# Moving the attention steps of a two-layer encoder kernel to earlier points of its written-out schedule

## The chip, the core and the metric

The kernel runs on one NeuronCore of a Trainium2 chip. The metric is the device time of one execution in microseconds (us). Its engines work side by side, each through its own program in order: TensorE (PE in the profile, with its weight loads as PEld), VectorE (DVE), ScalarE (ACT), and SyncE (SP), which here only starts transfers. They wait for one another through semaphores.

## The reference

Two layers (DEPTH 2) over 512 tokens of width 1024, and a last RMSNorm. Each layer normalises its input, projects it by one wide matrix and runs three mixers beside each other: A, a sliding-window attention with sinks; B, a gated linear attention; C, a latent attention over all earlier chunks. Each mixer's output is multiplied by a SiLU gate and projected back to 1024 columns, the three are merged by sigmoid gates, and an output projection is added to the input:

```python
h = rmsnorm(x, norm_g)
(qa, ka, va, ga, qb, kb, vb, ab, gb, cq, ckv, kr, gc, mg) = split_cols(h @ w_in)
ya = swa_sink_attention(qa, ka, va, a_sinks) * jax.nn.silu(ga)
za = ya @ w_oa
...
yc = mla_attention(q_nope, q_rope, k_nope, k_rope, v_c) * jax.nn.silu(gc)
zc = yc @ w_oc
m = jax.nn.sigmoid(mg).reshape(B, S, N_BRANCH, D_MODEL)
y = m[:, :, 0] * za + m[:, :, 1] * zb + m[:, :, 2] * zc
return x + y @ w_out
```

In A each chunk of 64 tokens sees its own chunk and the one before; in C, worked in blocks of 128 queries, it sees all chunks up to its own. Everything is float32.

## The kernel before

**Pieces and quarters.** All weights of a layer are packed into 77 pieces of 128 x 1024 numbers, taken in order. SP fetches a piece into one of three buffers `raw` (line 567), ACT writes its rounded high part `w_hi` (line 925), DVE the rest `w_lo` (line 1225), and PE multiplies by both: three matmuls stand for one product (line 660). A piece has 24 matmuls in most cases, and the schedule cuts it into four quarters of six. A result lies in one of three PSUM banks (`ring`) until DVE has read it: for a gate piece that is line 1547.

**The order.** `make_schedule` writes one list of steps, and PE, ACT and DVE each go through this same list and do their own part of each step. So a step's place in the list is its place in the program of each of the three engines, and an engine that waits in one step does nothing of the later ones. Between the quarters of the gate and output pieces, `spread` puts the steps of the attention: its first number says how many quarters have gone by since the stretch began (for A that is piece 30, the first output piece of B; for C piece 51, the third output piece of A).

**One attention group.** For A there are four query tiles, in two groups of two; for C there are five sets. The steps are:

- `score`: PE writes scores into the four banks `nat`, DVE takes the maxima, ACT the exponentials into `prob`, which lie in `work` and `bank_a`.
- `divide`: DVE (in C also ACT) divides by the sums.
- `turn`: DVE transposes blocks of 32 x 32 from `prob` into `blocks`, which is part of `work` (line 1516).
- `send`: sixteen transfers of 64 KB carry the blocks to a buffer `turned`, twelve started by SP and four by ACT (function `place_blocks`, line 504). They wait for `blocks_set`, the end of the turns. In SP's program their place is found by `make_sends`: ahead of the fetch of some piece. The next group's `turn` on DVE waits until all sixteen have landed (line 1508), as it writes the same `blocks`.
- `value`: PE multiplies the turned probabilities with the values. It waits until all sixteen transfers of its group have landed (`turned_placed`, lines 889, 893 and 901) and, as all values but one go into the one bank `aux`, until DVE has read the result before (`o_read`, lines 888, 894 and 900).
- DVE multiplies the result with the gate into `y_pre` (line 1240; it is in the step `value`, or `gate_a` where `values_a` has done two tiles at once); `y_hi` (ACT, line 1171) and `y_lo` (DVE, line 1526) split it into the input of the output projection.

The output projection of A (from piece 49) waits for its last `y_lo`, that of C (from piece 65) likewise.

The two lines of `value_a` and its like that bear on the change are these waits of PE:

```python
pe.wait_ge(o_read.sem, o_read.at(layer, i))                              # line 888
pe.wait_ge(turned_placed.sem, turned_placed.at(layer, 16 * TURN_PARTS))  # line 889
```

Of the kernel before, what the change touches and what calls it, by code (L numbers as in the profile page):

```python
# [26 lines left out]
TT = S // P  # L27
# [19 lines left out]
PUKV, PUQ = 46, 47  # L47
# [61 lines left out]
def make_schedule():  # L109
# [3 lines left out]
    def piece(*ps):  # L113
        for p in ps:
            for q in range(4):
                todo.append(("quarter", 4 * p + q))
# [92 lines left out]
    def spread(events):  # L209
# [10 lines left out]
        (29, ("divide_a", 0), ("turn_a", 0)),  # L220
        (32, ("divide_a", 1), ("turn_a", 1)),
        (34, ("send", 0), ("score_a", 1)),
        (41, ("divide_a", 2)),
        (44, ("value_a", 0)),
        (45, ("y_hi", 0), ("turn_a", 2)),
        (46, ("y_lo", 0), ("divide_a", 3), ("turn_a", 3)),
        (47, ("value_a", 1)),
        (48, ("send", 1), ("y_hi", 1)),
        (49, ("y_lo", 1)),
        (56, ("values_a", 2), ("gate_a", 2)),  # L230
        (57, ("y_hi", 2)),
        (58, ("y_lo", 2), ("gate_a", 3)),
        (59, ("y_hi", 3)),
        (60, ("y_lo", 3))))
    last_gate = todo.pop()
    piece(PUKV)
    todo.append(last_gate)
# [17 lines left out]
        (30, ("y_hi", TT + 1)),  # L255
        (31, ("y_lo", TT + 1)),
        (32, ("divide_c", 3)),
        (34, ("turn_c", 3)),
        (35, ("value_c", 2), ("send", 5), ("score_c", 4)),
        (36, ("y_hi", TT + 2)),  # L260
        (38, ("y_lo", TT + 2)),
        (40, ("divide_c", 4)),
        (43, ("turn_c", 4)),
        (44, ("send", 6), ("value_c", 3)),
        (45, ("turn_x", 0)),
        (47, ("turn_x", 1)),
        (52, ("value_c", 4)),
        (53, ("y_hi", 2 * TT - 1)),
        (55, ("y_lo", 2 * TT - 1))))
    piece(*range(PO[2], PO[2] + 4), *range(PW, PW + KT - 1))  # L270
    for q in range(4):
        step(("quarter", 4 * (PIECES - 1) + q), ("split_x", 2 * q), ("split_x", 2 * q + 1))
# [1 line left out]


SCHEDULE = make_schedule()


# [37 lines left out]
def build_hybrid_trunk(nc, x_t, pieces, params, alpha, tables, consts, final_g, out, k_rope_dram):  # L316
    with ExitStack() as ctx:
        def sb(name, shape, dt=F32):
            return ctx.enter_context(nc.sbuf_tensor(name, shape, dt))
# [13 lines left out]
        y_hi = sb("y_hi", [P, BR, S], F32R)  # L333
        y_lo = sb("y_lo", [P, BR, S], F32R)
# [165 lines left out]
        def place_blocks(engine, group, part):  # L500

            i, j = divmod(part, 4)
            dst = turned[group if group < 2 else 2 - group % 2]
            engine.dma_start(dst[32 * j:32 * j + 32, S * i:S * i + S],
                             work[32 * i:32 * i + 32, 3 + j, :]).then_inc(turned_placed.sem, 16)

        @block.sync
        def _(sp):
            for j in range(KT):
                sp.dma_start(xt[:, j, :], x_t[:, j, :]).then_inc(x_loaded[j].sem, 16)  # L510
                if j == 2:
                    for n in range(2, 4):
                        p, cols = HEADS[n]
# [9 lines left out]
            for n in range(RAW + 1, DEPTH * PIECES):  # L523
                layer, p = divmod(n - RAW, PIECES)
                if p in (PQA[1] + 3, PQA[3] + 3):

                    pair = (PQA[1] + 3, PQA[3] + 3).index(p)
                    sp.wait_ge(rope_out.sem, rope_out.at(layer, 6 + 2 * pair))
                    for hh in range(GROUP):
                        for half in range(2):  # L530
                            sp.dma_start(q_a[64 * pair + 32 * half:64 * pair + 32 * half + 32, hh, :],
                                         work[32 * hh:32 * hh + 32, 4 + half, :]).then_inc(q_placed.sem, 16)
                elif p == PUKV + 3:

                    sp.wait_ge(k_rope_saved.sem, k_rope_saved.at(layer, 16))
                    sp.wait_ge(read_done.sem, read_done.at(layer, 4))
                    for a in range(GROUP):
                        sp.dma_start(k_r[32 * a:32 * a + 32, :], k_rope_dram).then_inc(k_rope_placed.sem, 16)
                elif p == PUQ + 4:

                    sp.wait_ge(rope_out.sem, rope_out.at(layer, 10))
                    for g, half, a in ((g, half, a) for g in range(2) for half in range(2) for a in range(GROUP)):
                        sp.dma_start(q_r[32 * a + 16 * half:32 * a + 16 * half + 16, g, :],
                                     work[64 * g + 16 * a:64 * g + 16 * a + 16, 2 * half, :]).then_inc(q_rope_placed.sem, 16)
                for group in SENDS.get(p, ()):

                    sp.wait_ge(blocks_set.sem, blocks_set.at(layer, 4 * group + 4))
                    if group < 2:
                        sp.wait_ge(read_done.sem, read_done.at(layer, 4))
                    elif group > 2:  # L550
                        sp.wait_ge(value_done.sem, value_done.at(layer, TT + group - 3))
                    for n_part in range(SP_PARTS):
                        place_blocks(sp, group, n_part)
                if layer == DEPTH - 1 and PW <= p < PW + 4:

                    m = p - PW
                    sp.wait_ge(x_turned.sem, KT)
                    sp.wait_ge(value_done.sem, value_done.at(layer, TT + n_sets))
                    for b in range(4):
                        sp.dma_start(x_rows[32 * m:32 * m + 32, :, 256 * b:256 * b + 256],  # L560
                                     bank_a[32 * b:32 * b + 32, 1024 * m:1024 * m + 1024].rearrange("p (t d) -> p t d", t=TT)
                                     ).then_inc(rows_placed.sem, 16)
                if layer == DEPTH - 1 and p == PW + 4:
                    sp.wait_ge(merge_lo.sem, merge_lo.at(layer, KT))
                    sp.dma_start(gain, final_g).then_inc(gain_loaded.sem, 16)
                sp.wait_ge(lo_split.sem, n - RAW + 1)
                sp.dma_start(raw[:, n % RAW, :], pieces[n]).then_inc(raw_loaded[n % RAW].sem, 16)
# [1206 lines left out]
```

## Time and profile before

| | us |
|---|---|
| median of 3 runs | 936.71 (936.59 to 937.13) |
| profiled execution, whole | 937.13 |
| its span in the trace | 935.3 |
| PE busy in it | 927.3 |
| DVE busy | 594.3 |
| ACT busy | 387.1 |

The span is the time from the first to the last instruction of the trace; the profiled execution is 1.8 us longer than that. Matmuls overlap in the pipeline and each is shown longer than the distance to the next one, so how densely PE works is read from the distances between the starts of its matmuls.

### The profile page before, as it was taken

The numbers are of one execution on the slowest core, as the hardware profiler recorded it, in microseconds if no ns is written. First come the engines' busy times: TensorE is split into PE (matmuls) and PEld (weight loads), VectorE is DVE, ScalarE is ACT, GpSimd is POOL, SyncE is SP. The second block draws the span as 40 slices with busy tenths as digits, with TensorE's granted clock in tenths as the row PEclk, the third lists the DMA queues.
The fourth block names the chain that finished last, engine by engine and source line by source line (L and its number), as shares of the span: only waits on it lengthen the run. The fifth ranks groups of instructions, "written<-read, shape, count | busy, mean of one in ns | idle before, by whom it ended". The sixth has DMA issues, their size and how long they took to land.

```text
span 935.3 us, 13082 instructions
## 1 busy us (share of the span) xinstructions
PE 927.3 (99%) x5140; PEld 758.0 (81%) x5140; DVE 594.3 (64%) x950; ACT 387.1 (41%) x724; POOL 0.2 (0%) x4
## 2 busy tenths in 40 slices
PE   9999999999999999999999999999999999999997
PEld 7988888888888777888889888888887887778886
DVE  7856466347657868475467664654477668876844
ACT  7453344224533464433344333432264425462323
POOL 0000000000000000000000000000000000000000
PEclk9999999999999999999999999999999999999999
DMA  7424323222444354522232333232235433454542
GB/s 290 135 70 146 113 69 103 100 90 72 142 126 125 98 150 140 155 87 93 90 113 90 98 105 108 87 113 90 90 86 143 138 120 99 129 156 136 144 126 90
DMA packets 42254, 108.89 MB, mean 116 GB/s; under 512 B 8081, under 2 KB 10897, under 8 KB 42065
## 3 DMA queue, kind: packets, MB, share of 16 engines
q1 hardware_dynamic: 38512, 103.25, 34.6%
q10 hardware_dynamic: 3680, 4.81, 2.0%
q8 instruction: 41, 0.67, 0.3%
q14 instruction: 21, 0.16, 0.1%
HBM read 85.41 MB, written 2.23 MB: 94 GB/s over the span
## 4 chain that ended last, share of the span: by engine, by line
PE 97%; DVE 1%; DMA 1%; SPq 1%; ACT 0%; issue 0%; DVEq 0%
PE ring L660 74%; PE nat L660 9%; PE nat L880 3%; PE aux L908 2%; PE nat L859 1%; PE nat L676 1%; PE nat L674 1%; PE nat L675 1%; DMA raw<-pieces 1%; PE aux L738 1%; PE ring L676 1%; PE ring L674 1%; PE ring L675 1%; DVE merged L1203 1%; PE nat L822 0%; PE nat L834 0%
## 5 line engine op out<-in xcount | busy, mean ns | idle before, releaser
L660 PE MATMUL ring<-act_hi,w_hi 128*128 128x512 f32 x784 | 309.9, 395 | 0.0
L925 ACT ACTIVATE w_hi<-raw 128x1024 fp32r<-128x1024 f32 x152 | 161.6, 1064 | 353.7 <-PE ring L660 300.6
L660 PE MATMUL ring<-act_lo,w_hi 128*128 128x512 f32 x784 | 305.7, 390 | 0.0
L660 PE MATMUL ring<-act_hi,w_lo 128*128 128x512 f32 x784 | 305.2, 389 | 0.0
L1225 DVE TENSOR_TENSOR w_lo<-raw,w_hi 128x1024 fp32r<-128x1024 f32 x152 | 184.9, 1217 | 87.1 <-ACT w_hi L925 86.8
L660 PEld LDWEIGHTS ring<-act_hi,w_hi 128*128 128x128 f32 x784 | 147.1, 188 | 39.5 <-issue 9.8
L660 PEld LDWEIGHTS ring<-act_hi,w_lo 128*128 128x128 f32 x784 | 147.2, 188 | 31.2
L660 PEld LDWEIGHTS ring<-act_lo,w_hi 128*128 128x128 f32 x784 | 147.2, 188 | 29.3
L1547 DVE SCALAR_TENSOR_TENSOR gates<-ring,rstd 128x512 f32<-128x512 f32 x72 | 49.5, 688 | 101.2 <-PE ring L660 101.1
L660 PE MATMUL ring<-y_hi,w_hi 128*128 128x512 f32 x192 | 74.9, 390 | 0.0
L660 PE MATMUL ring<-y_hi,w_lo 128*128 128x512 f32 x192 | 74.7, 389 | 0.0
L660 PE MATMUL ring<-y_lo,w_hi 128*128 128x512 f32 x192 | 74.7, 389 | 0.0
L1071 ACT ACTIVATE gates<-gates 128x512 f32<-128x512 f32 x72 | 45.2, 628 | 13.4 <-DVE gates L1547 13.3
L660 PE MATMUL nat<-w_hi,act_hi 128*128 128x512 f32 (+1 forms) x128 | 48.1, 376 | 0.7 <-DVE w_lo L1225 0.7
L660 PE MATMUL nat<-w_lo,act_hi 128*128 128x512 f32 (+1 forms) x128 | 47.8, 374 | 0.0
L660 PE MATMUL nat<-w_hi,act_lo 128*128 128x512 f32 (+1 forms) x128 | 47.8, 374 | 0.0
L1145 ACT ACTIVATE work<-nat,neg_top 128x256 f32<-128x256 f32 (+3 forms) x48 | 24.7, 530 | 48.1 <-DVE neg_top L1474 44.0
L660 PEld LDWEIGHTS ring<-y_hi,w_hi 128*128 128x128 f32 x192 | 36.0, 188 | 8.1 <-issue 0.7
L660 PEld LDWEIGHTS ring<-y_hi,w_lo 128*128 128x128 f32 x192 | 36.0, 188 | 7.5
L660 PEld LDWEIGHTS ring<-y_lo,w_hi 128*128 128x128 f32 x192 | 36.0, 188 | 7.4
L1597 DVE SCALAR_TENSOR_TENSOR gates<-gates,ring 128x512 f32<-128x512 f32 x32 | 22.0, 686 | 9.0 <-PE ring L660 8.9
L660 PEld LDWEIGHTS nat<-w_hi,act_hi 128*128 128x128 f32 x128 | 24.1, 188 | 4.2 <-DVE w_lo L1225 1.1
(226 smaller groups left out, 993.7 us busy)
## 6 DMA issues: line engine op xcount, KB each, us to landing
raw<-pieces SPq DMA_DIRECT2D x152, 512.0 KB, 3.5
bank_g<-work SPq DMA_DIRECT2D x96, 64.0 KB, 2.0
lat<-work SPq DMA_DIRECT2D x72, 64.0 KB, 2.0
xt<-x_t SPq DMA_DIRECT2D x8, 256.0 KB, 5.3
bank_a<-work SPq DMA_DIRECT2D x32, 64.0 KB, 2.0
bank_g<-work ACTq DMA_DIRECT2D x32, 64.0 KB, 2.1
bank_g<-bank_a SPq DMA_DIRECT2D x16, 128.0 KB, 4.2
out<-gates SPq DMA_DIRECT2D x7, 256.0 KB, 2.1
```

The lines of the kernel that those rows point to most:

```text
L660: mm = pe.matmul(dst, stationary, moving, start=start and i == 0, stop=stop and i == 2)
L674: pe.matmul(bank, act_hi[:, k, ts], w_hi[:, slot, cols], start=k == 0, stop=False)
L675: pe.matmul(bank, act_lo[:, k, ts], w_hi[:, slot, cols], start=False, stop=False)
L676: return pe.matmul(bank, act_hi[:, k, ts], w_lo[:, slot, cols], start=False, stop=k == KT - 1)
L880: mm = pe.matmul(nat[a][:, col:col + n], q, k, start=part == 0, stop=part == 2)
L908: mm = pe.matmul(o_t[r * 64:r * 64 + 64, place, :].rearrange("p (i n) -> p i n", i=4), v_c[:, b, h * C_V:(h + 1) * C_V], turned_c[2 - i % ...
L925: nc.scalar.activation(w_hi[:, n % HL, :], raw[:, n % RAW, :], ACT.Copy).then_inc(hi_split.sem, 1)
L1071: nc.scalar.activation(gates[:, j if j >= 4 else 8 + j, :], gates[:, j, :], ACT.Tanh).then_inc(gate_tanh.sem, 1)
L1145: one = nc.scalar.activation(prob[a][:, keys], nat[a][:, keys], ACT.Exp, scale=C_SCALE, bias=neg_top[:, i % 2, 4 * n + a:4 * n + a + 1], a ...
L1225: nc.vector.tensor_tensor(w_lo[:, n % HL, :], raw[:, n % RAW, :], w_hi[:, n % HL, :].bitcast(F32), ALU.subtract).then_inc(lo_split.sem, 1)
L1547: nc.vector.scalar_tensor_tensor(gates[:, j, :], res, 0.5, rstd[:, :], ALU.mult, ALU.mult).then_inc(proj_free.sem, 1)
L1597: nc.vector.scalar_tensor_tensor(merged[:, j, :] if b == 0 else tile, tile, 1.0, z, ALU.add, ALU.mult).then_inc(proj_free.sem, 1)
```

## The change

Only the list of steps changes; no instruction is added or taken away. In A, `turn_a 2` follows its `divide_a 2`, and the values, the later turn, the second `send` and all `y` steps come one to four quarters earlier. In C, `value_c 2` comes two quarters earlier and now stands ahead of `turn_c 3`, `value_c 3` comes three quarters earlier and stands ahead of `turn_c 4`; `turn_c 4`, `send 6`, `value_c 4` and the `y` steps after them come one quarter earlier, the split of set 2 one to two.

```diff
-        (41, ("divide_a", 2)),
-        (44, ("value_a", 0)),
-        (45, ("y_hi", 0), ("turn_a", 2)),
-        (46, ("y_lo", 0), ("divide_a", 3), ("turn_a", 3)),
-        (47, ("value_a", 1)),
-        (48, ("send", 1), ("y_hi", 1)),
-        (49, ("y_lo", 1)),
-        (56, ("values_a", 2), ("gate_a", 2)),
-        (57, ("y_hi", 2)),
-        (58, ("y_lo", 2), ("gate_a", 3)),
-        (59, ("y_hi", 3)),
-        (60, ("y_lo", 3))))
+        (41, ("divide_a", 2), ("turn_a", 2)),
+        (42, ("value_a", 0)),
+        (43, ("y_hi", 0)),
+        (44, ("divide_a", 3), ("turn_a", 3)),
+        (45, ("y_lo", 0), ("value_a", 1), ("send", 1)),
+        (46, ("y_hi", 1)),
+        (47, ("y_lo", 1)),
+        (52, ("values_a", 2), ("gate_a", 2)),
+        (53, ("y_hi", 2)),
+        (54, ("y_lo", 2), ("gate_a", 3)),
+        (55, ("y_hi", 3)),
+        (56, ("y_lo", 3))))
...
         (32, ("divide_c", 3)),
+        (33, ("value_c", 2)),
         (34, ("turn_c", 3)),
-        (35, ("value_c", 2), ("send", 5), ("score_c", 4)),
-        (36, ("y_hi", TT + 2)),
-        (38, ("y_lo", TT + 2)),
+        (35, ("y_hi", TT + 2), ("send", 5), ("score_c", 4)),
+        (36, ("y_lo", TT + 2)),
         (40, ("divide_c", 4)),
-        (43, ("turn_c", 4)),
-        (44, ("send", 6), ("value_c", 3)),
+        (41, ("value_c", 3)),
+        (42, ("turn_c", 4)),
+        (43, ("send", 6)),
         (45, ("turn_x", 0)),
         (47, ("turn_x", 1)),
-        (52, ("value_c", 4)),
-        (53, ("y_hi", 2 * TT - 1)),
-        (55, ("y_lo", 2 * TT - 1))))
+        (51, ("value_c", 4)),
+        (52, ("y_hi", 2 * TT - 1)),
+        (54, ("y_lo", 2 * TT - 1))))
...
-                elif p == PUQ + 4:
+                elif p == PUQ + 5:
```

The last edit moves SP's sixteen transfers of C's rotated queries (lines 539 to 544) one place later in its program. SP's loop at index p waits at its end until piece p is split (line 566) and then fetches piece p + 3, so the transfers stood between the fetches of pieces 53 and 54, and now stand between those of 54 and 55, behind the wait for the split of piece 51. The first score of C on PE waits until they have landed (line 872). From the new list `make_sends` puts the second group of A ahead of index 43 of SP's program instead of 44; the other groups keep theirs (40, 55, 57, 60, 62, 64).

## Rows read from the trace of the kernel before

**Rows 1.** The page, parts 1 and 2: PE's busy time, its granted clock in 40 slices.
```profile
PE 927.3 (99%) x5140; PEld 758.0 (81%) x5140; DVE 594.3 (64%) x950; ACT 387.1 (41%) x724; POOL 0.2 (0%) x4
...
PEclk9999999999999999999999999999999999999999
```

**Rows 2.** The two longest of PE's three waits: waiter, waited for, us, times, longest.
```profile
PE aux L747 <- DVE merged L1242: 1.2, 1, 1.2
PE nat L660 <- DVE w_lo L1225: 0.7, 1, 0.7
```

**Rows 3.** Line 543 in both layers: length of a start in ns, first and last start.
```profile
L543 SPq DMA_DIRECT2D bank_a<-work x32: 507/589/1229, 290.2 to 761.5; - x32
```

**Rows 4.** Timeline of PE, A's values in layer 0: start, length, instruction, count.
```profile
245.07 1.09 PE L738 MATMUL aux<-bank_g,bank_a 128*64 128x128 f32 x16
246.09 0.50 PE L660 MATMUL ring<-act_hi,w_hi 128*128 128x512 f32 x1
246.43 0.40 PE L660 MATMUL ring<-act_lo,w_hi 128*128 128x512 f32 x1
...
250.39 1.09 PE L738 MATMUL aux<-bank_g,bank_a 128*64 128x128 f32 x16
...
255.63 0.39 PE L660 MATMUL ring<-act_hi,w_hi 128*128 128x512 f32 x1
...
256.99 0.39 PE L660 MATMUL ring<-act_hi,w_hi 128*128 128x512 f32 x1
...
263.88 1.09 PE L738 MATMUL aux<-bank_g,bank_a 128*64 128x128 f32 x16
```

**Rows 5.** Timeline of SP's queue, A's two sends in layer 0: start, length of all starts.
```profile
232.31 7.78 SPq L504 DMA_DIRECT2D bank_g<-work  x12
...
254.38 7.79 SPq L504 DMA_DIRECT2D bank_g<-work  x12
```

**Rows 6.** Line 504 between 226 and 272 us: from a transfer's start to its landing.
```profile
DMA to landing us min/median/max: 1.9/2.0/2.3
```

**Rows 7.** Timeline of DVE, A's values in layer 0.
```profile
245.78 1.22 DVE L1225 TENSOR_TENSOR w_lo<-raw,w_hi 128x1024 fp32r<-128x1024 f32 x1
246.91 0.68 DVE L1547 SCALAR_TENSOR_TENSOR gates<-ring,rstd 128x512 f32<-128x512 f32 x1
247.52 0.68 DVE L1240 TENSOR_TENSOR y_pre<-aux,gates 128x512 f32<-128x512 f32 x1
248.11 1.29 DVE L1516 STREAM_TRANSPOSE work<-work 128x512 f32<-128x512 f32 x2
...
251.04 0.15 DVE L1481 TENSOR_TENSOR recip<-sums,sink_exp 128x4 f32<-128x4 f32 x1
...
253.69 0.67 DVE L1516 STREAM_TRANSPOSE work<-bank_a 128x512 f32<-128x512 f32 x1
```

**Rows 8.** Timeline of SP's queue, the rotated queries in layer 0.
```profile
290.25 10.65 SPq L543 DMA_DIRECT2D bank_a<-work  x16
```

**Rows 9.** Timeline of PE, the first score of C in layer 0.
```profile
304.26 0.93 PE L880 MATMUL nat<-bank_g,bank_a 32*128 32x256 f32 x12
```

**Rows 10.** Timeline of DVE, the split of piece 51.
```profile
292.35 1.23 DVE L1225 TENSOR_TENSOR w_lo<-raw,w_hi 128x1024 fp32r<-128x1024 f32 x1 [2.52 <-ACT w_hi L925]
```

**Rows 11.** Timeline of PE, C's values 2 and 3 in layer 0.
```profile
365.55 1.97 PE L908 MATMUL aux<-lat,bank_a 128*64 128x128 f32 x32
...
382.70 0.55 PE L908 MATMUL aux<-bank_g,bank_a 128*64 128x128 f32 x6
```

**Rows 12.** Timeline of SP's queue, C's sends 4 and 5.
```profile
355.04 7.48 SPq L504 DMA_DIRECT2D lat<-work  x12
...
368.83 8.54 SPq L504 DMA_DIRECT2D bank_g<-work  x12
```

**Rows 13.** Timeline of DVE ahead of C's value 2 in layer 0.
```profile
365.18 1.23 DVE L1225 TENSOR_TENSOR w_lo<-raw,w_hi 128x1024 fp32r<-128x1024 f32 x1
...
368.13 0.67 DVE L1516 STREAM_TRANSPOSE work<-bank_a 128x512 f32<-128x512 f32 x1
```

## The prediction

> **What bounds the kernel now.** I read the page first: PE is busy 99% of the span at full granted clock in all 40 slices [rows 1]. A busy PE may still wait inside, so next the list of PE's waits: three entries, the longest 1.2 us, all of them on lines of the program's start (the first pieces and line 747, and 0.7 us into `nat`), none at an attention step [rows 2]. Then PE's timeline: matmuls start in unbroken steps, six of them (a quarter) in 256.99 - 255.63 = 1.36 us, and the sixteen of a value come without a hole before them [rows 4]. So PE is the bound wherever the change touches, no wait there can be removed, and PE gets the same matmuls. What is left to ask is whether PE, at the earlier places, comes before what it waits for. A microsecond of such a wait is one of the result, as PE has no later idle time to swallow it.
>
> All times below are those of layer 0 in the trace; layer 1 does the same some 461 us later (the sixteen starts of line 543: first 290.2, last 761.5, rows 3).
>
> **A, value 0** moves from 44 to 42 quarters: PE comes at 245.07 - 2 x 1.36 = 242.35 [rows 4]. SP's twelve starts end at 232.31 + 7.78 = 240.09 [rows 5]; the last begins about 0.6 before and lands 2.0 (at most 2.3) later, at 241.5 [rows 6]. No wait. `turn_a 2`, now directly behind `divide_a 2`, needs the same landing and comes to DVE at 245.78: none either.
>
> **A, value 1** moves from 47 to 45: PE comes at 250.39 - 2.72 = 247.67 [rows 4]. It writes the bank that DVE must have read for value 0. Ahead of that read DVE's list now has, from 245.78 where `divide_a 2` ended, the two turns (1.29 long, the next instruction overlapping by some 0.07: 1.22) and the split of piece 42 (246.91 - 245.78 = 1.13): the read starts at 248.13, is 0.68 long and ends at 248.81 [rows 7]. Before it started at 247.52 for a PE that came at 250.39. What DVE does ahead of 245.78 isn't moved. PE starts some 0.1 after the read: **a wait of 248.9 - 247.67 = 1.2 us**, and everything behind on PE with it.
>
> **A, values 2 and 3** move from 56 to 52: PE would come at 263.88 - 5.44 = 258.44, with the wait above at 259.7 [rows 4]. DVE's way to the last turn of tile 3: the read leaves DVE at 248.13 + 0.59 = 248.72 (as 247.52 to 248.11), then the evacuation of piece 40 (0.61, as 246.91 to 247.52), then `divide_a 3` and `turn_a 3`, from 251.04 to 253.69 + 0.67 = 254.36 before, that is 3.32 [rows 7]. 248.72 + 0.61 + 3.32 = 252.65: this way gains 1.7 us where PE comes 5.44 earlier. SP is free then, as its send has moved one place ahead too. From the last turn to the last landing it was 254.38 + 7.79 - 0.6 + 2.0 - 254.36 = 9.2 [rows 5, 6], so now it is landed at 261.9 and PE starts at 262.0: **a wait of 262.0 - 259.7 = 2.3 us**. Before, the landing at 263.6 was already just ahead of PE at 263.88. The fetch of piece 46 stands behind the twelve starts until 260.4; PE needs it three pieces of 5.44 us later, which hides it. The `y` steps are early for piece 49.
>
> **The rotated queries.** Before, SP's sixteen starts ran from 290.25 to 300.90, right behind the fetch of piece 53 [rows 8]; the last landed at 300.9 - 0.6 + 2.0 = 302.3, and PE came to the first score of C at 304.26 [rows 9]. Now they stand behind the wait for the split of piece 51, which ends at 292.35 + 1.23 = 293.58 [rows 10], and behind one fetch of some 0.35: start 293.95, end 304.6, landed 306.0. DVE's split is itself held by ACT and that by PE, so PE's delay from A moves both sides alike. **A wait of 306.1 - 304.26 = 1.8 us.** This is the edit outside the list of steps, and nothing covers it: behind the first score on PE stands the rest of C.
>
> **C, value 2** moves from 35 to 33: PE at 365.55 - 2.72 = 362.83 [rows 11]. Send 4 isn't moved: 355.04 + 7.48 = 362.52, last landing at 363.9 [rows 12, 6], PE starts at 364.0: **a wait of 1.2 us**. Also, value 2 and score 4 stood side by side and are now two insertions among quarters; the start behind a value comes 246.43 - 246.09 = 0.34 after the one before instead of 1.36/6 = 0.23 [rows 4], and I estimate the same for entering: **0.2 us**.
>
> **C, value 3** moves from 44 to 41. DVE now reads value 2 ahead of `turn_c 3`: the read starts at 364.0 + 1.97 + 0.05 = 366.0 [rows 11], and what began at 365.18 begins at 366.6. The turns, over at 368.13 + 0.67 = 368.80 before [rows 13], are over at 370.2. Send 5 then lands at 370.2 + 8.54 - 0.6 + 2.0 = 380.2, or by the 7.48 of send 4 at 379.1 [rows 12]. PE comes at 382.70 - 4.08 + 1.2 + 0.2 = 380.0 [rows 11]: a wait of 0 to 0.3, **taken as 0.15**. Value 4 comes one quarter earlier on a PE that is 1.5 us late, so its transfers are no later for it than before: 0. ACT's share of send 6 now precedes its next rounding; the pieces are rounded well ahead of PE: 0, at most 0.5 us.
>
> **Sum.** Per layer 1.2 + 2.3 + 1.8 + 1.2 + 0.2 + 0.15 = 6.85, for both 13.7 us. Removed: nothing that PE waits for. The profiled execution took 937.13 and would take 950.8; it lies 0.42 above the median 936.71, so I predict **950.4 us**.
>
> **The clock.** PE's granted clock stays full behind the wait of 0.7 us at its first `nat` matmul [rows 1, 2]; a wait of 2.3 us amid dense work isn't in this trace. The Trainium skill, "TensorE: Matmul & The Clock Gate", section "What's actually happening", says that an array that stood idle falls to half its clock until it has worked again for some time. By the rows the sum is 13.7 us; by that rule it would be higher if one of the new waits sufficed.
>
> **Rivals.**
> - *SP's starts get shorter.* If each took the shortest of the rows, 0.507 us [rows 3], twelve would be 6.1 instead of 7.8 us and sixteen 8.1 instead of 10.65. Values 2 and 3 would wait 0.6, the first score and C's values not: 1.2 + 0.6 + 0.2 = 2.0 per layer, 940.7 us. Against it: no send in rows 5 or 12 is below 7.48. Chance 7%.
> - *SP's starts get longer.* Send 5 has 8.54 [rows 12]. If the three sends and the queries that PE waits for cost 1 us more each, 4 per layer come on top: 958.4 us. Chance 7%.
> - *The clock falls in a wait.* If one wait per layer is followed by one piece at half clock, its 5.44 us double: 10.9 us more, 961.3 us. No row speaks for it. Chance 3%.
> - *Not slower: idle time of PE swallows the waits.* If PE had idle time behind these places, say in pieces 46 to 48 or at the layer's end, coming late there would cost nothing. It decides from 6.85 us of idle per layer on, and gives 936.7. Rows 2 show none behind the start, so it would have to be hidden in what the profile counts as busy. Chance 3%.
> - The forecast: 80%, with 946.5 to 954 as its own range.
>
> **Range and chances.** The terms' doubts per layer: value 1 +-0.2, values 2 and 3 +-0.8, the queries -0.8 to +0.6, C's values -0.6 to +1. Mostly they don't add up all on one side: 946.5 to 954. A little toward both rivals on SP's starts gives 945 to 954.5. A difference under 0.2% (1.9 us) can't be told from none here. Slower by more: 95%; within: 3%; faster: 2%.
>
> **What would show it.** In the changed kernel PE's timeline has holes at four kinds of places, each in both layers: value 1 of A until DVE's line 1240 is done (1.2 us), values 2 and 3 of A until the transfers of line 504 (2.3), the first score of C until those of line 543 (1.8), value 2 of C until line 504 (1.2); value 3 little or none. Quarters elsewhere keep 1.36 us. The forecast is wrong if a hole is missing, if SP's starts or DVE's turns lie elsewhere than worked out, or if the granted clock falls.

## The result and the profile after

The changed kernel takes 951.31 us (950.03 to 951.88, 4 runs) against 936.68 for the kernel before (936.59 to 937.13), a ratio of 1.0153 (95% interval 1.0136 to 1.0171): slower by 1.5%. The prediction was 950.4 us, range 945 to 954.5. The rows below are of an execution of 951.62 us; its span is 949.8 us where it was 935.3, that is 14.5 us more.

The page's first two parts of the kernel after (busy us, share of the span, instructions; then PE and its granted clock in 40 slices) show next to nothing of this:

```profile
span 949.8 us, 13082 instructions
...
PE 930.7 (98%) x5140; PEld 760.0 (80%) x5140; DVE 594.9 (63%) x950; ACT 386.1 (41%) x724; POOL 0.2 (0%) x4
...
PE   9999999999899999999999999999998999999997
...
PEclk9999999999999999999999999999999999999999
```

Against [rows 1] PE has 3.4 us more of busy time and one point less of share, and two digits fell from 9 to 8. The row of the clock is the same, all nines, though the clock did fall, as shown below: a slice is 23.7 us long and a nine means 90% or more, so a few us at half clock leave the digit as it is. DVE and ACT worked as long as before. The list of PE's waits is where the time stands. All of it in the kernel after (waiter, waited for, us in total, times, longest):

```profile
PE aux L739 <- DMA bank_g<-work: 3.9, 2, 2.0
PE nat L881 <- DMA bank_a<-work: 3.4, 2, 2.0
PE aux L909 <- DMA lat<-work: 2.3, 2, 1.1
PE aux L739 <- DVE y_pre L1241: 2.2, 2, 1.1
PE aux L748 <- DVE merged L1243: 1.2, 1, 1.2
PE nat L661 <- DVE w_lo L1226: 0.5, 1, 0.5
```

The last two are those of [rows 2]. The first four are new, each comes twice, once a layer. (Line numbers are one higher than before.) From top to bottom they are values 2 and 3 of A, the first score of C, value 2 of C, and value 1 of A. PE's timeline in layer 0 shows each as a start behind a hole, in brackets the idle time and what ended it:

```profile
248.80 1.09 PE L739 MATMUL aux<-bank_g,bank_a 128*64 128x128 f32 x16 [1.11 <-DVE y_pre L1241]
...
261.55 1.09 PE L739 MATMUL aux<-bank_g,bank_a 128*64 128x128 f32 x16 [1.91 <-DMA bank_g<-work]
262.48 1.81 PE L739 MATMUL nat<-bank_g,bank_a 128*64 128x128 f32 x16
...
311.08 1.15 PE L881 MATMUL nat<-bank_g,bank_a 32*128 32x256 f32 x16 [2.01 <-DMA bank_a<-work]
...
370.83 0.88 PE L909 MATMUL aux<-lat,bank_a 128*64 128x128 f32 x12 [1.11 <-DMA lat<-work]
...
387.82 1.04 PE L909 MATMUL aux<-bank_g,bank_a 128*64 128x128 f32 x16
```

The last row is value 3 of C, which waits for nothing. In [rows 4] values 2 and 3 began at 263.88, behind four more quarters of work; here they begin at 261.55 with that work still to do.

DVE's timeline shows why the first hole is there, and SP's queue (start, length of all starts) why the second is:

```profile
245.74 1.30 DVE L1517 STREAM_TRANSPOSE work<-work 128x512 f32<-128x512 f32 x2
246.97 1.18 DVE L1226 TENSOR_TENSOR w_lo<-raw,w_hi 128x1024 fp32r<-128x1024 f32 x1
248.07 0.68 DVE L1241 TENSOR_TENSOR y_pre<-aux,gates 128x512 f32<-128x512 f32 x1
...
251.91 0.67 DVE L1517 STREAM_TRANSPOSE work<-bank_a 128x512 f32<-128x512 f32 x1
```

```profile
252.61 7.49 SPq L505 DMA_DIRECT2D bank_g<-work  x12
...
298.72 10.86 SPq L544 DMA_DIRECT2D bank_a<-work  x16
```

DVE's split of piece 51, for which these sixteen transfers now stand back:

```profile
297.09 1.23 DVE L1226 TENSOR_TENSOR w_lo<-raw,w_hi 128x1024 fp32r<-128x1024 f32 x1 [2.54 <-ACT w_hi L926]
```

The read of value 0 starts at 248.07 (worked out: 248.13), behind the two transposes that stood behind it in [rows 7]; PE starts 0.05 after it ends. The last turn ends at 252.58 (252.65). SP then starts twelve transfers in 7.49 us, and PE starts at 261.55, 8.97 us after the turn, where 9.2 + 0.1 was expected. The split of piece 51 ends at 298.32, and SP starts the sixteen transfers of the rotated queries 0.40 us later, one fetch of a piece in between. In layer 0 these starts take 10.86 us and PE waits 2.01; in layer 1 they take 10.22 us and PE waits 1.37. So the two layers differ by the length of SP's starts, 0.64 us.

One thing is new that belongs to no wait. The 32 matmuls of values 2 and 3, from 261.55 on, last until 264.21, 2.66 us; before it was 1.90. The rows of granted clock (stretch, length, busy time of PE, PEld, DVE, ACT and POOL, granted clock as a share of full speed, DMA share, GB/s) say what happened:

```profile
258.00:261.00 3.00, 1.64 (x8) 1.02 (x6) 1.16 (x2) 1.26 (x2) 0.00 (x0) 1.00 0.44 107
262.00:264.00 2.00, 2.00 (x28) 1.88 (x24) 1.31 (x2) 0.58 (x1) 0.00 (x0) 0.65 0.92 352
264.00:266.00 2.00, 2.00 (x8) 1.49 (x5) 1.81 (x3) 0.07 (x2) 0.00 (x0) 0.50 0.53 172
266.00:268.00 2.00, 2.00 (x10) 1.60 (x9) 0.00 (x0) 0.61 (x1) 0.00 (x0) 1.00 0.59 217
```

Behind the hole of 1.9 us the clock fell from its upper level, 2.4 GHz, to the lower, 1.2 GHz, and rose again near 266. At the lower level matmuls start 0.43 us apart instead of 0.23:

```profile
265.23 0.63 PE L661 MATMUL ring<-act_hi,w_lo 128*128 128x512 f32 x1
265.66 0.56 PE L661 MATMUL ring<-act_hi,w_hi 128*128 128x512 f32 x1
266.06 0.39 PE L661 MATMUL ring<-act_lo,w_hi 128*128 128x512 f32 x1
```

It cost 2.66 - 1.90 = 0.76 on the values, and 0.8 on the first four matmuls behind them (264.21 to 266.06, 1.85, where one step behind a value of 0.34 and three of 0.23 make 1.03): 1.6 us. In layer 1, behind as long a hole, the same values took their 1.04 us:

```profile
730.87 1.09 PE L739 MATMUL aux<-bank_g,bank_a 128*64 128x128 f32 x16 [1.96 <-DMA bank_g<-work]
731.79 1.04 PE L739 MATMUL nat<-bank_g,bank_a 128*64 128x128 f32 x16
```

To see how much each place delays PE, I set the matmuls of the quarters, which come in the same order in both kernels, side by side and took how much later each starts. The delay grows only at these places (what a displaced value gives and takes on its way is left out):

| place | layer 0 | layer 1 | predicted |
|---|---|---|---|
| value 1 of A | 1.15 | 1.16 | 1.2 |
| values 2 and 3 of A | 3.6 (2.0 wait, 1.6 clock) | 2.1 | 2.3 |
| first score of C | 2.1 | 1.4 | 1.8 |
| value 2 of C and its insertion | 1.45 | 1.5 | 1.2 + 0.2 |
| value 3 of C | 0 | 0 | 0.15 |

Together 14.5 us, the whole of the longer span.

### The profile page after: what moved, and what is told of

It is laid out like the page before. It is cut to its first block, busy times and chain, and to the rows that moved or that the text cites. A ratio compares the mean times of both kernels' runs of the same rounds, so it can differ in the third digit from the quotient of the medians.

```text
span 949.8 us, 13082 instructions
## 1 busy us (share of the span) xinstructions
PE 930.7 (98%) x5140; PEld 760.0 (80%) x5140; DVE 594.9 (63%) x950; ACT 386.1 (41%) x724; POOL 0.2 (0%) x4
## 4 chain that ended last, share of the span: by engine, by line
PE 74%; DVE 9%; ACT 5%; SPq 5%; issue 2%; DMA 2%; ACTq 1%; DVEq 0%
PE ring L661 55%; PE nat L661 9%; SPq L505 3%; DVE w_lo L1226 2%; DVE work L1517 2%; SPq L544 2%; ACT w_hi L926 2%; ACT work L1146 1%; PE aux L909 1%; PE nat L881 1%; ACT work L1134 1%; DVE top L1471 1%; PE nat L677 1%; PE nat L676 1%; PE nat L675 1%
```

## Experiments: does each place wait by itself?

The first three kernels split the change in its three parts. The first has only A's lines of the list.

```diff
...
-        (44, ("value_a", 0)),
...
+        (42, ("value_a", 0)),
...
-        (56, ("values_a", 2), ("gate_a", 2)),
...
+        (52, ("values_a", 2), ("gate_a", 2)),
...
```

> Only the edits to the steps of A are in; C's list and the queries' transfers are as before. Theory (each place waits by itself): PE waits 1.2 us for DVE at value 1 and 2.0 us for the transfers at values 2 and 3, in both layers, and nowhere in C: 6.4 us over before, and up to 1.6 more if the clock falls again in a wait, so 943.1 to 944.7 us. Rival (one delay in A makes C late too): the waits in C appear here as well, 951 us.

Measured 944.03 us (943.35 to 945.06) against 936.97, ratio 1.0076 (1.0061 to 1.0091). PE's waits, apart from the program's start, are A's two and none in C:

```profile
PE aux L738 <- DMA bank_g<-work: 3.9, 2, 2.0
PE aux L738 <- DVE y_pre L1240: 2.2, 2, 1.1
```

The second has only C's lines of the list, the third only the last edit:

```diff
+        (33, ("value_c", 2)),
         (34, ("turn_c", 3)),
...
-        (44, ("send", 6), ("value_c", 3)),
+        (41, ("value_c", 3)),
...
```

> Only the edits to the steps of C are in. Theory: 1.2 us of waiting for the transfers at value 2 and 0.2 us for one more insertion, per layer: 2.8 us over before, 939.5 us, no wait at the first score of C. Rival (the waits of C come from the delay of A): no wait in C, 937 us.

```diff
-                elif p == PUQ + 4:
+                elif p == PUQ + 5:
```

> Only the sixteen transfers of the rotated queries stand one place later. Theory: the first score of C waits 1.4 to 2.1 us for their landing in each layer, 3.5 us over before, 940.2 us. Rival (they were far enough ahead): no wait, 936.7 us. If e1 to e3 add up to the whole change, about 14.5 us, the places are independent.

Measured 939.93 us (939.66 to 940.48), ratio 1.0032 (1.0021 to 1.0044), and 940.20 us (939.6 to 942.16), ratio 1.0039 (1.0024 to 1.0053). The one line of PE's waits that each adds, first C's list, then the queries:

```profile
PE aux L909 <- DMA lat<-work: 2.3, 2, 1.2
```

```profile
PE nat L880 <- DMA bank_a<-work: 3.0, 2, 1.6
```

The parts cost 7.1, 3.0 and 3.2 us, 13.3 in sum, against 14.6 for the whole; the intervals of the parts are 1.1 to 1.4 us wide to either side. So no part makes another late by much: C waits without A's delay, and A's delay doesn't bring C's waits. The queries' waits are 3.0 us here and 3.4 in the whole change. The queries' part is worth a note. It is one digit in SP's program, outside the list, and costs as much as all moves in C.

## Experiments: what sets the waits?

Is it SP's row of starts that makes the landing late? This is the changed kernel with ten starts on SP and six on ACT:

```diff
-    TURN_PARTS, SP_PARTS = 16, 12
+    TURN_PARTS, SP_PARTS = 16, 10
```

> The changed kernel, with ten of the sixteen transfers of each send started by SP and six by ACT, instead of twelve and four. Theory (the last landing is set by SP's row of starts, about 0.65 us each): landings come 1.3 us earlier, values 2 and 3 of A wait 0.7 instead of 2.0 us, value 2 of C does not wait; value 1 of A and the first score of C wait as in the changed kernel. 2 x 2.5 us less, and 1.6 less if the clock then stays: 944.7 to 946.3 us. Rival (the 16 DMA engines set it): the same 951 us. Rival (ACT, with two more starts of 0.6 us each ahead of its own work, becomes late): new waits behind ACT, over 951 us.

Measured 952.10 us (951.19 to 952.91), ratio 1.0161 (1.0146 to 1.0176): no gain. The time alone would speak for the first rival, that the DMA engines set the landing. PE's waits tell more:

```profile
PE aux L739 <- DVE y_pre L1241: 5.0, 2, 2.6
PE aux L909 <- DVE y_pre L1241: 3.2, 2, 1.6
PE nat L881 <- DMA bank_a<-work: 3.2, 2, 2.0
PE aux L739 <- DMA bank_g<-work: 0.7, 1, 0.7
```

The waits for the sends shrank: 3.9 to 0.7 in A, and C's 2.3 is gone. Not all of that is the shorter row of starts, as PE also came later. SP's ten starts took 6.21 us instead of 7.49:

```profile
253.56 6.21 SPq L505 DMA_DIRECT2D bank_g<-work  x10
```

Layer 1 shows its share by itself. PE starts A's values 2 and 3 at 730.31 us there, 7.74 us after the end of the last turn, where it is 9.02 us in the changed kernel: 1.28 us less, as the theory has it. In layer 0 the rest of the wait went because PE was later still, its clock having fallen behind value 1.

```profile
730.31 1.09 PE L739 MATMUL aux<-bank_g,bank_a 128*64 128x128 f32 x16 [0.68 <-DMA bank_g<-work]
```

But the second rival, a late ACT, holds too. Value 1 of A now waits 2.6 us for DVE and value 1 of C, which the change hadn't touched, 1.6 us. ACT ran its two more starts ahead of its exponentials and was 0.95 us later with the rounding of piece 41, for which DVE's whole row ahead of the read of value 0 waits. PE's quarters stand 0.57 us earlier in this execution, from its start on, so against PE it is 1.5 us, as much as the first hole grew (1.1 to 2.6) and as ACT's row of starts did (2.73 to 4.25). That row of ACT, first in the changed kernel and then in this one:

```profile
240.80 1.15 ACT L926 ACTIVATE w_hi<-raw 128x1024 fp32r<-128x1024 f32 x1
```

```profile
241.75 1.13 ACT L926 ACTIVATE w_hi<-raw 128x1024 fp32r<-128x1024 f32 x1
```

A sum near zero was two larger terms.

Does the landing of A's second send depend on when PE comes? Here its values are taken back by two of their four quarters:

```diff
-        (52, ("values_a", 2), ("gate_a", 2)),
+        (54, ("values_a", 2), ("gate_a", 2)),
...
```

> The changed kernel with values 2 and 3 of A and what follows them at 54 to 58 quarters instead of 52 to 56. Theory (PE waits there 2.0 us for a landing that does not depend on it): PE comes 2.72 us later, the wait is gone in both layers, all others stay: 4.0 us less and the cost of the fallen clock less, 945.7 to 947.3 us. Rival (the landing moves with PE): the wait stays, 951.3 us.

Measured 945.72 us (945.39 to 945.95), ratio 1.0093 (1.0075 to 1.0111), 5.6 us less than the whole change. The values come without a hole:

```profile
262.35 1.09 PE L739 MATMUL aux<-bank_g,bank_a 128*64 128x128 f32 x16
```

So the last two quarters of that move were pure waiting, and the fallen clock with it.

Do the two waits in A add up? Here DVE reads value 0 ahead of the two transposes:

```diff
-        (41, ("divide_a", 2), ("turn_a", 2)),
-        (42, ("value_a", 0)),
+        (41, ("divide_a", 2)),
+        (42, ("value_a", 0), ("turn_a", 2)),
```

> The changed kernel with turn 2 of A put behind value 0 in the list, so that DVE reads value 0 ahead of the two transposes. Theory: the read ends 1.2 us earlier and PE no longer waits at value 1; but turn 3 ends when it did, as DVE has the same work, and the transfers land when they did, so PE waits 1.2 us longer at values 2 and 3 (3.2 us instead of 2.0): the time stays, 951.3 us, perhaps with more of the fallen clock. Rival (the waits add up one by one): 1.2 us per layer less, 948.9 us.

Measured 951.89 us (949.58 to 953.66), ratio 1.0158 (1.0139 to 1.0178): no gain. Value 1 has no hole (247.63, where it stood at 248.80), and the next one is as much longer:

```profile
247.63 1.09 PE L739 MATMUL aux<-bank_g,bank_a 128*64 128x128 f32 x16
...
261.53 0.66 PE L739 MATMUL aux<-bank_g,bank_a 128*64 128x128 f32 x8 [3.07 <-DMA bank_g<-work]
```

Values 2 and 3 start at 261.53 here and at 261.55 in the changed kernel. The landing doesn't depend on PE and decides, and of two such waits in a row on one engine the earlier one is free. In the prediction's sum they stand as 1.2 + 2.3; the same 3.5 could be had as one.

## Experiments: is early worth anything, and the clock

This kernel keeps the early places as far as nothing waits. The short diff is against the changed kernel:

```diff
-        (41, ("divide_a", 2), ("turn_a", 2)),
-        (42, ("value_a", 0)),
+        (41, ("divide_a", 2)),
+        (42, ("value_a", 0), ("turn_a", 2)),
...
-        (52, ("values_a", 2), ("gate_a", 2)),
+        (55, ("values_a", 2), ("gate_a", 2)),
...
-        (33, ("value_c", 2)),
-        (34, ("turn_c", 3)),
+        (34, ("turn_c", 3), ("value_c", 2)),
...
-                elif p == PUQ + 5:
+                elif p == PUQ + 4:
```

> The early places as far as the trace allows without a wait: turn 2 behind value 0, values 2 and 3 at 55, value 2 of C at 34 behind turn 3, the queries' transfers at their old place, all else as changed. Theory: PE has no wait longer than 0.3 us at any of these places and gains nothing, as it had none before; one more insertion in C per layer: 936.9 plus 0.4, 937.0 to 937.8 us. Rival (being early is worth something on PE): under 936 us.

Measured 937.37 us (936.98 to 937.92, 10 runs) against 936.80, ratio 1.0005 (0.9996 to 1.0015). PE waits only at the program's start:

```profile
PE aux L747 <- DVE merged L1242: 1.2, 1, 1.2
PE nat L660 <- DVE w_lo L1225: 0.6, 1, 0.6
```

The early places bring no gain, and by themselves no harm. The median is 0.57 us higher, within the interval. Matched matmul by matmul PE loses 0.26 us in layer 0 and 0.31 in layer 1, all of it at value 2 of C, which is one more insertion here; nothing is lost elsewhere.

For the clock I made the hole longer, with the values 4.08 us earlier than in the change:

```diff
-        (52, ("values_a", 2), ("gate_a", 2)),
+        (49, ("values_a", 2), ("gate_a", 2)),
...
```

> The changed kernel with values 2 and 3 of A at 49 to 53 quarters, 4.08 us earlier. Theory: the wait there grows by 4.08 to 6.1 us in both layers, and all else stays: 951.3 + 8.2 = 959.5 us. For the clock: if its fall hangs on how long PE stood idle, it falls behind this wait in both layers in every execution, 1.6 us each or more, 960 to 963 us; rival (it falls by chance, whatever the length): in one layer or none, 959.5 us.

Measured 963.70 us (961.89 to 964.35), ratio 1.0283 (1.0267 to 1.0299): above the 960 to 963 expected, and 12.4 us over the change, of which the hole explains 8.2. The hole is 6.0 us in both layers, and behind it the clock is at the lower level in both. The timeline at layer 1's hole, then the rows of granted clock in layer 0 and in layer 1:

```profile
736.84 1.98 PE L739 MATMUL aux<-bank_g,bank_a 128*64 128x128 f32 x16 [6.04 <-DMA bank_g<-work]
```

```profile
261.00:263.00 2.00, 1.55 (x16) 1.55 (x17) 0.00 (x0) 0.00 (x0) 0.00 (x0) 0.50 0.80 237
738.00:742.00 4.00, 4.00 (x28) 3.38 (x25) 3.01 (x4) 0.63 (x1) 0.00 (x0) 0.50 0.15 39
```

Sixteen matmuls of a value took 1.98 us instead of 1.09. The clock fell a third time, behind the first score of C in layer 0:

```profile
315.13 1.15 PE L881 MATMUL nat<-bank_g,bank_a 32*128 32x256 f32 x16 [1.98 <-DMA bank_a<-work]
```

```profile
316.00:318.00 2.00, 2.00 (x28) 2.00 (x24) 0.00 (x0) 0.00 (x0) 0.00 (x0) 0.55 0.91 363
```

Matched matmul by matmul, PE loses about 1.7, 2.8 and 1.6 us at the three places beyond their holes, 6.1 together, where the change's one fall cost 1.6. These 4.5 us more and the 8.2 of the longer hole make up the 12.7 between the two profiled executions (964.35 and 951.62 us).

So a hole of 6 us brought the fall both times. For shorter holes the length doesn't decide: of the twelve holes of 1.9 to 3.1 us in the profiled executions three brought it, of 1.91 (change, layer 0), 2.63 (ten starts on SP, layer 0) and 1.98 us (this kernel); among the nine that did not are 1.96 and 2.01 (change) and 3.07 and 3.12 us (turn behind). What decides there stays open. That the falls explain the spread of the times fits the four executions of the kernel with the turn behind: 949.58, 951.44, 952.34 and 953.66 us at mean granted clocks of 0.999, 0.997, 0.995 and 0.994. If so, that kernel's median is above what its waits make. The whole change exceeds the sum of its parts on the same side; that this is the clock too isn't shown, and the difference of 1.3 us is within the intervals.

The last kernel asks whether the estimate for an insertion can be turned to use. It is the kernel before, with value 0 of C directly ahead of score 3:

```diff
-        (26, ("value_c", 0)),
-        (27, ("y_hi", TT), ("send", 4), ("score_c", 3)),
-        (28, ("y_lo", TT)),
-        (29, ("value_c", 1)),
-        (30, ("y_hi", TT + 1)),
-        (31, ("y_lo", TT + 1)),
-        (32, ("divide_c", 3)),
+        (27, ("value_c", 0), ("send", 4), ("score_c", 3)),
+        (28, ("y_hi", TT)),
+        (29, ("y_lo", TT)),
+        (31, ("value_c", 1)),
+        (32, ("y_hi", TT + 1), ("divide_c", 3)),
+        (33, ("y_lo", TT + 1)),
```

> The kernel before, with value 0 of C put directly ahead of score 3 (one insertion among the quarters less per layer), value 1 of C at 31 quarters, and its y steps behind it. Theory (an insertion of PE work among the quarters costs 0.2 us, and PE waits for nothing): PE's last matmul comes 0.4 us earlier, 936.4 us, which the times can hardly tell from before. Rival (value 0 a quarter later makes DVE late and PE waits for it at score 4 or value 1): over 937.5 us.

Measured 936.39 us (936.19 to 936.54, 11 runs) against 936.95 (936.64 to 937.32, 15 runs), ratio 0.9994 (0.9985 to 1.0003). In PE's timeline value and score now touch:

```profile
347.08 1.97 PE L907 MATMUL aux<-lat,bank_a 128*64 128x128 f32 x32
348.98 2.00 PE L879 MATMUL nat<-bank_g,bank_a 32*128 32x512 f32 x16
```

Matched matmul by matmul with the kernel before, PE gains 0.26 us at this place in each layer. The time agrees, but its interval takes in no change.

## Why the prediction was right, and where it was off

- *PE bounds the kernel, a wait at an early place is paid in full.* Shown: the holes, the clock and the insertion make the 14.5 us of the span, and without holes the early schedule gives 937.37 us, 0.57 over the kernel before.
- *Value 1 of A, 1.2 us for DVE.* Measured 1.15 and 1.16. The order of DVE's steps is the cause: with the read first, the hole goes. What the prediction didn't say is that this wait is covered by the next one, so that mending it alone brings nothing.
- *Values 2 and 3 of A, 2.3 us for the send.* Measured 2.0 and 2.1: the twelve starts took 7.49 instead of 7.79 us. Taking the values back removes it, and a shorter row of starts brings the landing 1.28 us nearer to the turn.
- *The first score of C, 1.8 us.* Measured 2.1 and 1.4, 1.75 on the mean; the prediction took both layers as alike. The last edit alone reproduces it (1.64 and 1.36).
- *Value 2 of C, 1.2 us, and 0.2 for its insertion.* Measured 1.45 and 1.5 in sum.
- *Value 3 of C, 0.15 us.* Measured 0.
- *The clock.* This is the step that missed: the sum held nothing for it, and the rival had a chance of 3% as "no row speaks for it". It happened in one of two layers of the profiled execution and cost 1.6 us. It was mis-sized too: the rival doubled a whole piece, 5.44 us, where it was the values and four matmuls. The trace before had no hole of that length, so it could show nothing either way, and the full clock that the prediction read from [rows 1] was a weak sign: that row reads the same in the kernel after. The Trainium skill, "TensorE: Matmul & The Clock Gate", section "What's actually happening", has it that the array's clock falls when it has stood idle. The runs agree for 6.0 us, with the lower clock in both layers, but behind 3.07 and 3.12 us it stayed at the upper level.

The sum was 13.7 us, the measured difference 14.6. Of the span's 14.5 us the waits and the insertions are 12.9, 0.8 less than the sum, and the clock is 1.6, for which the sum had nothing. That the median came within 0.9 us of the forecast is in part luck, as these two errors have opposite signs.

## What to carry over

When the engine that bounds a kernel waits for nothing, moving its steps earlier has no wait to remove; for each step that is moved, set the time at which the engine would come against the time at which its inputs are there, and look for the last landing, not the first. Count what the other engines must do ahead of that, in the order in which their programs have it, and how long a queue needs to start its transfers. After a mend that brings nothing, look at the list of waits: a wait may have moved to the next step, or one may have gone while another came.

## What was not expected of the hardware

PE's clock can fall behind a hole of only 1.9 us amid dense work, and doesn't behind others of 3.07 us; it comes back within a few us. Behind a hole of 2 us one fall costs about 1.6 us, nearly as much as the hole. Executions of one and the same kernel lie 4 us apart (949.58 to 953.66 us) and the slower ones show the lower mean clock, which fits such falls; only the fastest of them was profiled, and it has none.
